# Order of the last weight split, the last gate and the last gating product in the steps of a stick-breaking attention layer

## The diff under test

Two of the lists are reordered. On ScalarE the fourth weight piece's casts come in front of the last gate's sigmoid instead of at the end of the step. On VectorE the fourth piece's subtractions come right after the third's, then the last gate's product, then the last gating product; before, the order was gating product, gate's product, split of `gated`, fourth piece. TensorE's list is as it was. GpSimd's list follows VectorE's, but it acts only on C and M, whose order stays.

```diff
 ACT_A = [("W", 0), ("C", 0), ("W", 1), ("S", 0), ("C", 1), ("X", 0), ("W", 2), ("D", 0), ("T", 0), ("X", 1), ("C", 2),
          ("D", 1), ("T", 1), ("T", 2), ("C", 3), ("M", 0), ("D", 2), ("X", 2), ("T", 3), ("X", 3), ("D", 3), ("T", 4),
-         ("G", 0), ("X", 4), ("T", 5), ("T", 6), ("T", 7), ("T", 8), ("G", 1), ("Z", 0), ("H", 0), ("W", 3)]
+         ("G", 0), ("X", 4), ("T", 5), ("T", 6), ("T", 7), ("T", 8), ("W", 3), ("G", 1), ("Z", 0), ("H", 0)]
 DVE_A = [("C", 0), ("N", 0), ("C", 1), ("S", 0), ("N", 1), ("D", 0), ("O", 0), ("C", 2), ("W", 0), ("D", 1), ("C", 3),
          ("N", 2), ("M", 0), ("N", 3), ("O", 1), ("D", 2), ("D", 3), ("O", 2), ("G", 0), ("O", 3), ("W", 1), ("V", 0),
-         ("W", 2), ("O", 4), ("G", 1), ("H", 0), ("W", 3)]
+         ("W", 2), ("W", 3), ("G", 1), ("O", 4), ("H", 0)]
```

## What the kernel has to compute

```python
def sb_attend(q, k, v, t0):
    z = jnp.einsum('bqhd,bkhd->bhqk', q, k) * (SB_HEAD_DIM ** -0.5)
    mask = tk[None, :] < tq[:, None]
    log_stay = jnp.where(mask, jax.nn.log_sigmoid(-z), 0.0)
    after = lax.cumsum(log_stay, axis=3, reverse=True) - log_stay
    w = jnp.where(mask, jnp.exp(jax.nn.log_sigmoid(z) + after), 0.0)
    return jnp.einsum('bhqk,bkhd->bqhd', w, v)
...
            h = rms_norm(x, p["g_pre_a"][i])
            q, k, v, gate = sb_project(h, p["w_in_a"][i], p["g_q_a"][i], p["g_k_a"][i])
...
            x = x + gated_out(o, gate, p["w_o_a"][i])   # (silu(gate) * o) @ w_o
```

## The kernel as it stood

| | |
|---|---|
| median of 3 runs | 780.62 us (780.27 to 782.2) |
| the profiled execution's own time | 781.31 us |
| its span | 779.5 us |
| TensorE busy | 740.3 us (95%), 4769 products |
| VectorE busy | 435.1 us (56%) |
| ScalarE busy | 323.7 us (42%) |
| chain of waits that ended last, TensorE's share | 84% |
| chain of waits that ended last, VectorE's and ScalarE's shares | 6% and 4% |

### One profiled run, no edit

The page is one execution under the profiler, slowest core; times in us unless marked ns, Lnnn a source line. Parts: engine busy times, 40 slices in busy tenths (PEclk is TensorE's granted clock), DMA queues, the critical chain, the costliest instruction groups (busy, mean ns, idle before and its releaser), DMA issues.

```text
span 779.5 us, 13646 instructions
## 1 busy us (share of the span) xinstructions
PE 740.3 (95%) x4769; PEld 610.8 (78%) x4769; DVE 435.1 (56%) x1068; ACT 323.7 (42%) x824; POOL 117.6 (15%) x184
## 2 busy tenths in 40 slices
PE   5999999999999999999997999999999999999996
PEld 4888888888888888678896799997766776765685
DVE  5638575757576767642346334166665665655433
ACT  7354444454444443424624324243343442444421
POOL 3212011111111111000112100422212112120011
PEclk9999999999999999999999999999999999999998
DMA  8441313222222222160342412211010011013303
GB/s 243 120 139 48 97 58 89 62 82 62 81 62 82 64 82 79 59 222 27 142 145 65 144 55 95 95 49 48 25 47 25 2 59 50 0 40 101 118 1 114
DMA packets 69722, 61.95 MB, mean 79 GB/s; under 512 B 7561, under 2 KB 56225, under 8 KB 69665
## 3 DMA queue, kind: packets, MB, share of 16 engines
q1 hardware_dynamic: 69664, 61.20, 24.9%
HBM read 51.02 MB, written 10.17 MB: 78 GB/s over the span
## 4 chain that ended last, share of the span: by engine, by line
PE 84%; DVE 6%; ACT 4%; issue 2%; POOL 1%; DMA 1%; SPq 0%; DVEq 0%; ACTq 0%; POOLq 0%
PE bank L492 16%; PE bank L494 15%; PE bank L493 15%; PE bank L793 3%; PE bank L827 3%; PE bank L803 3%; PE bank L837 2%; PE bank L1107 2%; PE bank L1135 2%; PE bank L839 2%; PE bank L838 2%; PE bank L1152 2%; PE bank L1154 2%; PE bank L1153 2%; PE bank L1105 2%
## 5 line engine op out<-in xcount | busy, mean ns | idle before, releaser
L492 PE MATMUL bank<-whi,hthi 128*128 128x384 f32 (+3 forms) x376 | 131.4, 350 | 7.6 <-DVE wlo L1898 6.8
L493 PE MATMUL bank<-wlo,hthi 128*128 128x384 f32 (+3 forms) x376 | 126.0, 335 | 0.0
L494 PE MATMUL bank<-whi,htlo 128*128 128x384 f32 (+3 forms) x376 | 125.9, 335 | 0.0
L492 PEld LDWEIGHTS bank<-whi,hthi 128*128 128x128 f32 x376 | 71.1, 189 | 15.4 <-issue 7.6
L492 PE MATMUL bank<-hthi,whi 128*128 128x272 f32 x256 | 75.2, 294 | 0.0
L494 PE MATMUL bank<-hthi,wlo 128*128 128x272 f32 x256 | 73.6, 287 | 0.0
L493 PE MATMUL bank<-htlo,whi 128*128 128x272 f32 x256 | 73.5, 287 | 0.0
L1898 DVE SCALAR_TENSOR_TENSOR wlo<-raw,g_col,whi 128x512 fp32r<-128x512 f32 (+2 forms) x104 | 69.1, 710 | 7.5 <-ACT whi L1270 7.5
L493 PEld LDWEIGHTS bank<-wlo,hthi 128*128 128x128 f32 x376 | 71.3, 190 | 1.6
L494 PEld LDWEIGHTS bank<-whi,htlo 128*128 128x128 f32 x376 | 71.0, 189 | 1.9
L1270 ACT ACTIVATE whi<-raw,g_col 128x512 fp32r<-128x512 f32 (+2 forms) x104 | 64.8, 687 | 15.6 <-PE bank L839 15.6
(11 more groups left out here) (220 smaller groups left out, 1534.2 us busy)
## 6 DMA issues: line engine op xcount, KB each, us to landing
raw<-in_w_in_a SPq DMA_DIRECT2D x64, 256.0 KB, 3.5
raw<-in_w_in_b SPq DMA_DIRECT2D x24, 256.0 KB, 3.1
raw<-in_w_o_a SPq DMA_DIRECT2D x16, 256.0 KB, 2.9
raw<-in_w_kv_b SPq DMA_DIRECT2D x16, 256.0 KB, 3.0
raw<-in_w_o_b SPq DMA_DIRECT2D x16, 256.0 KB, 3.4
raw<-in_w_q_b SPq DMA_DIRECT2D x16, 192.0 KB, 2.4
x_in<-in_x_prompt SPq DMA_DIRECT2D x4, 512.0 KB, 5.3
out<-qkn SPq DMA_DIRECT2D x8, 256.0 KB, 2.4
```

The costliest lines, as they stand in the source:

```text
L492: eng.matmul(dst, st[0], mv[0], start=(k == 0), stop=False)
L493: eng.matmul(dst, st[0], mv[1], start=False, stop=False)
L494: mm = eng.matmul(dst, st[1], mv[0], start=False, stop=(k == n - 1))
```

## On the chip

Change in run time: -0.79%.

With the change the kernel took 774.71 us (median of 6 runs, 773.9 to 775.47) against 780.63 us before (6 runs beside it, 780.26 to 782.2): a ratio of 0.9921, 95% interval 0.9908 to 0.9934, 5.9 us less. The profiled execution took 774.07 us, its span is 772.3 us.

A forecast was written before the change was run, and what follows sets the result against it. The prediction took TensorE to bound the kernel where the change acts. Six boundaries at 0.8 us gave 4.8 us off the path, less a little returning in later waits: 776.0 us, range 774.4 to 778.6.

The forecast's parts named there:

- Size of a boundary: After each of steps 0 to 5, TensorE's k = 6 starts late, awaiting VectorE's low part: 0.75 to 0.9 us each.
- The casts and subtractions fit ahead: Two casts (1.3 us) fit ScalarE's 3.54 us idle before the last sigmoid; VectorE's fourth piece ends about 125, wanted at 126.97.
- No new wait from the later gate product: Gate product and last gating product come 1 to 1.5 us later; the second chunk's product needs the first only later.
- The way to the other side: Late gating product delays ScalarE's combined high part and next step's first square; TensorE's wait cancels the saving: about 781 us.
- Step 6 splits a piece that nobody needs so soon.: Boundary from step 6 to step 7: its fourth piece is not needed soon, so only steps 0 to 5 count.
- Less a little that comes back in later waits of the step.: In later waits of the step, a little of the 4.8 us saved at six boundaries returns; no size given.

## Afterwards

### Why the prediction was right, and what it left out

The prediction was 776.0 us, faster; measured were 774.71 us against 780.63. The main cause is the one it gave: in each of steps 0 to 5 the fourth weight piece was split last. TensorE begins the next step with a chunk (a part of the next pair's projection, a sum over eight k) that wants this piece at its seventh k, k = 6, and it stood still until VectorE had subtracted the piece. With the piece split earlier the distance from step 0's cache score (a product of TensorE near the start of each step) to step 6's, which holds the six boundaries between these steps, fell from 226.25 to 221.38 us. With the piece moved and nothing else, it was 221.39 us and the kernel took 775.17 us.

The measured time lies near the low end of the range (774.4), 1.3 us under the number: 0.6 us come from a seventh boundary that the sum put at nothing, 0.3 us because the six boundaries gave 4.87 us where the forecast had 4.6 left of them, and 0.4 us lie outside the changed stage. The steps of the prediction, one by one:

- **Size of a boundary.** It was put at 0.75 to 0.9 us, from the start of k = 6 against the beat of k = 4 and 5 (one k each 0.53 us), and 4.8 us for six. Measured: 0.81 us, 4.87 for six. The idle time that the profile gives to this wait (3.4 us in six) would have given too little: it ends when the product starts, while the loss against the beat also holds the tail of the product before and the slower restart. At a boundary of 0.61 us idle, k = 7 started 0.85 us late.
- **The casts and subtractions fit ahead.** ScalarE had 3.54 us free before the last gate's sigmoid; after the change the casts take 1.32 of it and 2.31 us stay free. VectorE's subtraction ends at 123.96, 2.07 us before k = 6 starts.
- **No new wait from the later gate product.** The gate's product and the gating product were to come 1 to 1.5 us later. Against the first product of the next step's first chunk they came 0.78 and 1.33 us later, and TensorE got no new wait from it. But the order of the gate and the gating product is not free in itself: with that swap alone, and the piece left at the end of the step, the kernel took 783.84 us against 780.86, because the gating product then waits for the gate's sigmoid and hands its delay on through the split of `gated` to the fourth piece. With the piece moved and the order of the two left as it was, the steps took what they took with the whole change: in it the swap is worth nothing.
- **The way to the other side.** The prediction feared that the late gating product would push the split of `gated` on ScalarE, and the square of the next step's first chunk behind it, until TensorE waits there. The push came but found room: in the step read, the split started 1.86 us after the first product of that chunk, against 0.54 before, and ScalarE still stood idle 0.76 us before the square, waiting for TensorE (1.69 before).
- **"Step 6 splits a piece that nobody needs so soon."** This is the term of the sum that was short. The piece is not wanted, but its cast stood in ScalarE's list in front of the first sigmoid of step 7, for which TensorE waits. From step 6's cache score to step 7's first big score it was 33.52 us before and 32.92 after, 0.60 less; with the old order put back in step 6 alone it was 33.47 again, and TensorE waited 0.99 us for that sigmoid instead of 0.59. So a job that nobody waits for still delayed what stood behind it in its engine's list. The Trainium skill lists ScalarE's and VectorE's queues as strictly first in, first out ("TensorE: Matmul & The Clock Gate", the specification table at its top). This case's trace agrees, where the sigmoid starts only as the 1.04 us cast in front of it comes to its end.
- **"Less a little that comes back in later waits of the step."** Nothing came back: over the six boundaries the time from k = 5 to k = 7 became 4.88 us shorter, and the whole way from step 0 to step 6 became shorter by as much, 4.87 us.

ScalarE's casts moved alone gave 777.48 us, 0.50 of the 0.81 us a boundary: both engines' halves of the split are on the path, one behind the other, and moving the first only uncovers what stands in front of the second.

The 5.47 us of these seven boundaries stand against 5.9 us between the medians. The rest is within the spread of the runs. The traces show one thing that can move it, the granted clock after a wait early in the second layer, which the change does not touch; between the executions at a mean clock of 0.994 to 0.996 the difference is 5.55 us.

The Trainium skill says of a gap that keeps coming back on the engine that should be full that there may not be enough buffers for the next tile ("Perfetto Trace Analysis", Optimization Strategy). This was not the reason here: the same gap came back six times, and it went away with the order of two lists and no buffer more.

### What to carry to other kernels

A wait that returns at the start of every step can be worth its size times the number of steps, as here; take its size from the beat of the waiting engine and not from the row of the waits alone. Where engines go through fixed lists, look for what stands in front of the job that is waited for: put jobs whose inputs are ready into a gap of the engine, ahead of jobs that wait for somebody. Check both halves of a two-engine job, and also what the end of a list holds up at the head of the next one.

### What the runs showed of the hardware

After the same wait of 2.9 us in the second layer, in which TensorE ran no product, it came back at full clock in some executions and at a lower one in others. The mean granted clock over the 4 us around the restart was 0.57 in the trace of before and 1.00 in that of after, with 128x512 products at 0.63 us and at 0.39 to 0.40 us; four of the six traces of this case show the drop (0.57 to 0.65) and two don't. In the trace of before the clock was 0.50 from 428 to 430 us and 1.00 again from 431. It cost 1.5 us there, a quarter of the change's whole effect. The Trainium skill gives the clock two levels, 1.2 and 2.4 GHz ("TensorE: Matmul & The Clock Gate", Part 1: The HAM clock gate); the 0.50 of this trace is the lower one. What decides between the two outcomes stays open.

Two single profiles should therefore not be subtracted end from end: the distances between marks inside the changed stage repeated to 0.01 us in kernels with the same order there, while the spans of six executions of one kernel lay up to 1.6 us apart.
